# Latent attention with its no-position heads and rotary parts laid out apart, and rotary tables made inside the second expert stage

## The diff under test

The columns of the query projection are laid out apart: first the 128 columns without position of all eight heads, then the 64 rotary columns of all heads, so that two heads' rotary parts fill 128 rows, and the projection has 12 fills of 128 rows where it had 16. The 64 rotary key columns stand twice in the input projection; the turning matrix is 128 by 128, and the turned query parts are two matmuls instead of four. The rotated key is written into two tiles that are zero in one half of their rows, and a head's rotary score product runs over 128 rows against the tile of its half. The first sum of squares stands ahead of the fourth input tile, the turned key stands among the query fills, and the matmuls of zeros around them are gone (12 in the first attention alone, 5 in each). Scores are kept negated, so that VectorE takes a minimum and no negation is needed. The tables are made in the last pass of the second expert stage, two after each of its first two experts, and the positions are loaded in that stage; its gated products use another buffer than those of the first expert stage. The diff, cut to its core:

```diff
-    mswap = np.zeros((P, 64), f)
-    for r in range(64):
-        if r < 32:
+    mswap = np.zeros((P, P), f)
+    for r in range(P):
+        if r % 64 < 32:
             mswap[r + 32, r] = -1.0
         else:
             mswap[r - 32, r] = 1.0
-    causal = np.stack([np.where(t[None] <= (qc * P + row)[:, None], 0.0, NEG) for qc in range(TC)], axis=1)
+    causal = np.stack([np.where(t[None] <= (qc * P + row)[:, None], 0.0, -NEG) for qc in range(TC)], axis=1)
...
+    def key_part_twice(m):
+        m = np.asarray(m)
+        return np.concatenate([m, m[:, -64:]], axis=1)
+
+    def heads_apart(m):
+        m = np.asarray(m).reshape(-1, 8, 192)
+        return np.concatenate([m[:, :, 0:P].reshape(-1, 8 * P), m[:, :, P:192].reshape(-1, 8 * 64)], axis=1)
+
...
-                f = fills(p + "qup", [0, 1, 2, 3] * 4)
+                f = fills(p + "qup", [0, 1, 2, 3] * 3)
                 us[1].used = f[-1].full
-                fills(p + "qrot", [4, 5] * 2)
+                fills(p + "qrot", [4, 5])
...
-        rope_x, rope_k = region(W + 4096, [N]), region(W + 4352, [N])
-        pos_i = region(W + 4608, [N]).bitcast(I32)
-        pos_f = region(W + 4864, [N])
-        ml_const = region(W, [576])
-        ml_swap = ml_const[:, 0:64]
-        ml_causal = ml_const[:, 64:576].rearrange("p (q k) -> p q k", q=TC)
-        ml_s = region(W + 576, [4, N])
-        ml_rows = region(W + 576, [2, 512])
-        ml_pT = region(W + 1600, [2, 2, N])
+        pos_f, rope_k = region(19456, [N]), region(19712, [N])
+        pos_i = rope_k.bitcast(I32)
+        ml_const = region(W, [640])
+        ml_swap = ml_const[:, 0:P]
+        ml_causal = ml_const[:, P:640].rearrange("p (q k) -> p q k", q=TC)
+        ml_s = region(W + 640, [4, N])
+        ml_pT = region(W + 1664, [2, 2, N])
+        ml_km = region(W + 2688, [2, N])
...
-        ml_qpe = region(W + 7424, [8, N])
-        ml_qt = region(W + 9472, [8, N])
+        ml_qpe = region(W + 7424, [4, N])
+        ml_qt = region(W + 9472, [4, N])
...
                 for m, f in enumerate(plan[p + "lat"]):
-                    rows = P if m < 3 else 64
                     f.open(pe)
                     for q in range(KC):
                         if m == 0 and q % 2 == 0:
                             plan[p + "norm"][q // 2].free.wait(pe)
-                        mm = nc.tensor.matmul(PS[0:rows, f.bank, 0:N], w[:, q, m * P:m * P + rows], uT[:, q, 0:N],
+                        mm = nc.tensor.matmul(PS[:, f.bank, 0:N], w[:, q, m * P:(m + 1) * P], uT[:, q, 0:N],
                                               start=(q == 0), stop=(q == KC - 1))
                     mm.then_inc(f.full.sem, 1)
-                if j == 0:
-                    plan[p + "ms"][0].open(pe)
-                    fill_time(plan[p + "ms"][0], 12)
-                stat_pe(pe, c, 2, plan[p + "ms"][0], N)
+                    if m == 2:
+                        stat_pe(pe, c, 2, plan[p + "ms"][0], N)
                 stat_pe(pe, c, 1, plan[p + "ms"][1], N)
 
-                f = plan[p + "kper"][0]
-                f.open(pe)
-                fill_time(f, 5)
-                pe.wait_ge(S("ml_const"), 16 * (j + 1))
-                plan[p + "lat"][3].free.wait(pe)
-                nc.tensor.matmul(PS[0:64, f.bank, 0:N], ml_swap[0:64, :], ml_kpe[0:64, :], start=True, stop=True)\
-                    .then_inc(f.full.sem, 1)
+                def turned_key():
+
+                    f = plan[p + "kper"][0]
+                    f.open(pe)
+                    pe.wait_ge(S("ml_const"), 16 * (j + 1))
+                    plan[p + "lat"][3].free.wait(pe)
+                    nc.tensor.matmul(PS[:, f.bank, 0:N], ml_swap, ml_kpe, start=True, stop=True)\
+                        .then_inc(f.full.sem, 1)
+
+                def turned_pairs(r):
+
+                    f = plan[p + "qrot"][r]
+                    plan[p + "qup"][2 * r].free.wait(pe)
+                    plan[p + "qup"][2 * r + 1].free.wait(pe)
+                    f.open(pe)
+                    nc.tensor.matmul(PS[:, f.bank, :], ml_swap,
+                                     ml_qpe[:, 2 * r:2 * r + 2, :].rearrange("p h t -> p (h t)"),
+                                     start=True, stop=True).then_inc(f.full.sem, 1)
 
                 w = wview(us[1], 2)
                 us[1].landed.wait(pe)
                 plan[p + "lat"][0].free.wait(pe)
                 plan[p + "lat"][1].free.wait(pe)
-                for h in range(8):
-                    for part, (o, rows) in enumerate(((0, P), (P, 64))):
-                        f = plan[p + "qup"][2 * h + part]
-                        f.open(pe)
-                        for q in range(2):
-                            mm = nc.tensor.matmul(PS[0:rows, f.bank, 0:N], w[:, q, h * 192 + o:h * 192 + o + rows],
-                                                  ml_qlat[:, q, :], start=(q == 0), stop=(q == 1))
-                        mm.then_inc(f.full.sem, 1)
+                for n, f in enumerate(plan[p + "qup"]):
+                    if n == 6:
+                        turned_key()
+                    if n in (8, 10):
+                        turned_pairs(n // 2 - 4)
+                    o = (8 + n if n < 4 else n - 4) * P
+                    f.open(pe)
+                    for q in range(2):
+                        mm = nc.tensor.matmul(PS[:, f.bank, 0:N], w[:, q, o:o + P], ml_qlat[:, q, :],
+                                              start=(q == 0), stop=(q == 1))
+                    mm.then_inc(f.full.sem, 1)
 
...
-                def turned_pair(r):
-
-                    f = plan[p + "qrot"][r]
-                    plan[p + "qup"][4 * r + 1].free.wait(pe)
-                    plan[p + "qup"][4 * r + 3].free.wait(pe)
-                    f.open(pe)
-                    nc.tensor.matmul(PS[0:64, f.bank, :], ml_swap[0:64, :],
-                                     ml_qpe[0:64, 2 * r:2 * r + 2, :].rearrange("p h t -> p (h t)"),
-                                     start=True, stop=True).then_inc(f.full.sem, 1)
-
                 for m, f in enumerate(plan[p + "kvup"]):
-                    if m in (2, 4, 6, 8):
-                        turned_pair(m // 2 - 1)
...
-                    nc.tensor.matmul(PS[:, f.bank, 0:width], ml_qpe[0:64, h, qc * P:(qc + 1) * P],
-                                     ml_kpe[0:64, 0:width], start=False, stop=True).then_inc(f.full.sem, 1)
+                    nc.tensor.matmul(PS[:, f.bank, 0:width], ml_qpe[:, h // 2, qc * P:(qc + 1) * P],
+                                     ml_km[:, h % 2, 0:width], start=False, stop=True).then_inc(f.full.sem, 1)
...
+                if l:
+                    act.wait_ge(S("moe_hi"), 4 * l + 2 * ns)
+                    act.wait_ge(S("moe_lo"), 4 * l + 2 * ns)
+                    act.dma_start(pos_i, a["positions_2"].to_broadcast([P, N])).then_inc(S("pos"), 16)
+                with act.Fori(1, 4 - l) as it:
                     for j in range(4):
                         expert_act(j, it)
+                if l:
+                    for j in range(4):
+                        expert_act(j, 3)
+                        if j == 1:
+                            for r in range(4):
+                                act.wait_ge(S("tab_arg"), r + 1)
+                                nc.scalar.activation(rope_tab[:, r, :], rope_tab[:, r, :], ACT.Sin).then_inc(S("tab"), 1)
...
-                if j == 0:
-                    for r in range(4):
-                        act.wait_ge(S("tab_arg"), r + 1)
-                        nc.scalar.activation(rope_tab[:, r, :], rope_tab[:, r, :], ACT.Sin).then_inc(S("tab"), 1)
-                    log_exp_tables()
...
-                copy_act(act, lat[3], ml_kpe[0:64, :], PS[0:64, lat[3].bank, 0:N])
-                for h in range(8):
-                    f = plan[p + "qup"][2 * h]
-                    copy_act(act, f, ml_qn[:, h, :], PS[:, f.bank, 0:N])
-                    f = plan[p + "qup"][2 * h + 1]
-                    copy_act(act, f, ml_qpe[0:64, h, :], PS[0:64, f.bank, 0:N])
+                copy_act(act, lat[3], ml_kpe, PS[:, lat[3].bank, 0:N])
+                for n, f in enumerate(plan[p + "qup"]):
+                    copy_act(act, f, ml_qpe[:, n, :] if n < 4 else ml_qn[:, n - 4, :], PS[:, f.bank, 0:N])
...
-                    nc.scalar.activation(ml_s[:, i2 % 4, 0:width], ml_s[:, i2 % 4, 0:width], ACT.Exp,
+                    nc.scalar.activation(ml_s[:, i2 % 4, 0:width], ml_s[:, i2 % 4, 0:width], ACT.Exp, scale=-1.0,
...
-            plan["moe1_combine"][-1].free.wait(act)
-            act.dma_start(pos_i, a["positions_2"].to_broadcast([P, N])).then_inc(S("pos"), 16)
...
+            def rope_args(r):
+
+                if r == 0:
+                    dve.wait_ge(S("pos"), 16)
+                    ch.do(V_.tensor_copy(pos_f, pos_i))
+                ch.do(TS(rope_tab[:, r, :], pos_f, invf[:, r // 2:r // 2 + 1], None, ALU.mult))
```

(60 more changed lines are left out.)

## The computation

```python
MLA_HEADS, MLA_Q_RANK, MLA_KV_RANK, MLA_NOPE, MLA_ROPE, MLA_V = 8, 256, 128, 128, 64, 128

def rope_tables(positions, dim):
    inv_freq = ROPE_BASE ** (-jnp.arange(0, dim, 2, dtype=jnp.float32) / dim)
    ang = positions.astype(jnp.float32)[..., None] * inv_freq
    return jnp.cos(ang)[:, :, None, :], jnp.sin(ang)[:, :, None, :]

def mla_mixer(h, positions, w_in, q_norm, kv_norm, w_q_up, w_kv_up, w_out):
    b, s, _ = h.shape
    q_lat, kv_lat, k_pe = jnp.split(h @ w_in, [MLA_Q_RANK, MLA_Q_RANK + MLA_KV_RANK], axis=-1)
    cos, sin = rope_tables(positions, MLA_ROPE)
    q = (rms_norm_2(q_lat, q_norm) @ w_q_up).reshape(b, s, MLA_HEADS, MLA_NOPE + MLA_ROPE)
    q_nope, q_pe = jnp.split(q, [MLA_NOPE], axis=-1)
    q = jnp.concatenate([q_nope, apply_rope(q_pe, cos, sin)], axis=-1)
    kv = (rms_norm_2(kv_lat, kv_norm) @ w_kv_up).reshape(b, s, MLA_HEADS, MLA_NOPE + MLA_V)
    k_nope, v = jnp.split(kv, [MLA_NOPE], axis=-1)
    k_pe = apply_rope(k_pe[:, :, None, :], cos, sin)
    k = jnp.concatenate([k_nope, jnp.broadcast_to(k_pe, (b, s, MLA_HEADS, MLA_ROPE))], axis=-1)
    o = blocked_causal_softmax(q, k, v, (MLA_NOPE + MLA_ROPE) ** -0.5)
    return o.reshape(b, s, MLA_HEADS * MLA_V) @ w_out
```

## Where the time went without the edit

| what | value |
|---|---|
| time, median of 3 runs | 2794.3 us (2793.15 to 2794.65) |
| span of the profiled execution | 2794.9 us |
| TensorE (PE) busy | 2576.1 us, 92% |
| VectorE (DVE) busy | 1361.0 us, 49% |
| ScalarE (ACT) busy | 982.2 us, 35% |
| chain that ended last | PE 69%, DMA 21%, DVE 5%, ACT 3%, issue 2% |
| HBM read | 793.64 MB, 284 GB/s over the span |

### Its profile

One profiled execution on the slowest core, in us unless ns is written; L12 is line 12 of the kernel. 1 busy time (PEld: TensorE's weight loads), 2 busy tenths in 40 slices (PEclk: granted clock), 3 DMA queues, 4 the chain that ended last, 5 costly groups with the idle time before them and its releaser, 6 DMA issues.

```text
span 2794.9 us, 35049 instructions
## 1 busy us (share of the span) xinstructions
PE 2576.1 (92%) x13483; PEld 1709.3 (61%) x13483; DVE 1361.0 (49%) x2340; ACT 982.2 (35%) x1810; POOL 25.9 (1%) x47
## 2 busy tenths in 40 slices
PE   8999987777899999877789999999999999999999
PEld 5656432222465553222235789878989988985887
DVE  3884100001276520000015787668787468865776
ACT  4224210010121320000014645566555456544544
POOL 0000000000000000000000000000000000000000
PEclk9999999999999999999999999999999999999999
DMA  8883799999955469999992486617866427852242
GB/s 356 335 371 118 329 420 428 429 428 428 428 211 206 176 276 426 427 428 428 429 427 89 177 336 269 245 61 274 323 253 274 151 120 289 343 219 91 91 183 102
DMA packets 59505, 796.32 MB, mean 285 GB/s; under 512 B 8636, under 2 KB 9916, under 8 KB 10748
## 3 DMA queue, kind: packets, MB, share of 16 engines
q1 hardware_dynamic: 55664, 790.13, 69.0%
q10 hardware_dynamic: 3724, 4.59, 0.5%
HBM read 793.64 MB, written 1.05 MB: 284 GB/s over the span
## 4 chain that ended last, share of the span: by engine, by line
PE 69%; DMA 21%; DVE 5%; ACT 3%; issue 2%; ACTq 0%; POOL 0%; SPq 0%; DVEq 0%; POOLq 0%
PE banks L2208 12%; PE banks L2226 10%; DMA ring<-in_t_up 8%; DMA ring<-in_t_down 7%; PE banks L1593 6%; PE banks L950 6%; DMA ring<-in_t_gate 5%; PE banks L963 5%; PE banks L1664 4%; PE banks L1611 3%; PE banks L2220 2%; PE banks L1710 2%; PE banks L1449 1%; PE banks L1806 1%; PE banks L705 1%
## 5 line engine op out<-in xcount | busy, mean ns | idle before, releaser
L1593 PE MATMUL banks<-ring,arena 128*64 128x512 f32 x1920 | 433.0, 596 | 105.4 <-DMA ring<-in_t_up 53.1
L2927 DVE TENSOR_TENSOR arena<-arena,banks 128x512 f32<-128x512 f32 x32 | 22.0, 688 | 785.7 <-PE banks L1593 785.7
L1593 PEld LDWEIGHTS banks<-ring,arena 128*64 128x64 f32 x1920 | 139.7, 137 | 394.3 <-issue 264.8
L3444 DVE TENSOR_TENSOR ring_lo<-ring,w_hi 128x1024 fp32r<-128x1024 f32 x256 | 312.8, 1223 | 130.7 <-ACT w_hi L2697 128.4
L2697 ACT CAST w_hi<-ring 128x1024 fp32r<-128x1024 f32 x256 | 268.4, 1053 | 268.3 <-PE banks L2208 155.1
L2226 PE MATMUL banks<-u_pair,w_hi 128*128 128x256 f32 x1536 | 277.2, 283 | 1.3 <-DVE u_pair L1234 1.3
L2362 ACT COPY arena<-banks 32x512 f32 (+1 forms) x96 | 55.3, 576 | 547.2 <-PE banks L1611 546.5
L2226 PEld LDWEIGHTS banks<-u_pair,w_hi 128*128 128x128 f32 x1536 | 240.1, 192 | 3.5 <-ACT arena L1204 2.8
L1611 PE MATMUL banks<-ring,arena 128*64 128x512 f32 x896 | 202.8, 597 | 26.4 <-DVE arena L2929 13.2
L2226 PE MATMUL banks<-u_pair,ring_lo 128*128 128x256 f32 x768 | 217.3, 283 | 0.0
L2208 PE MATMUL banks<-ring_lo,ffn_h_hi 128*128 128x512 f32 x512 | 199.4, 389 | 0.0
(11 more groups left out here) (416 smaller groups left out, 4342.0 us busy)
## 6 DMA issues: line engine op xcount, KB each, us to landing
ring<-in_t_ffn SPq DMA_DIRECT2D x64, 2048.0 KB, 7.8
ring<-in_t_gate SPq DMA_DIRECT2D x60, 2048.0 KB, 30.3
ring<-in_t_up SPq DMA_DIRECT2D x60, 2048.0 KB, 30.4
ring<-in_t_down SPq DMA_DIRECT2D x56, 2048.0 KB, 27.7
ring<-in_t_ada_dots SPq DMA_DIRECT2D x48, 2048.0 KB, 9.7
ring<-in_t_ada SPq DMA_DIRECT2D x24, 2048.0 KB, 17.4
ring<-in_t_ret_in SPq DMA_DIRECT2D x12, 2048.0 KB, 9.0
arena<-in_t_down SPq DMA_DIRECT2D x8, 2048.0 KB, 40.2
```

Of the source, the lines that this page charges most:

```text
L1593: mm = nc.tensor.matmul(PS[64 * h:64 * h + 64, f.bank, :], x_cur[:, b, k, :], wview(u, 4)[:, k % 4, h * 512:(h + 1) * 512], start=(k == 0) ...
L3444: TT(w_lo, w, w_hi[:, n % 4].bitcast(F32), ALU.subtract).then_inc(S("ffn_w_lo"), 1)
```

## Expected

The prediction took TensorE to bound both latent attention stages, broken by one dependent run before the queries. Savings of 12.3 + 4.7 + 1.7 + 1.4 = 20.1 us gave 2774.2 us, range 2767 to 2782 us.

## On the chip

Change in run time: -1.2%.

| | before | after |
|---|---|---|
| time, median of 4 runs | 2794.18 us (2793.15 to 2794.65) | 2761.76 us (2758.66 to 2762.87) |
| ratio | | 0.988, 95% interval 0.9868 to 0.9891 |
| span of the profiled execution | 2794.9 us | 2761.1 us |

The kernel is 32.4 us faster; 20.1 us were forecast. First the page after: the busy times (behind them the counts), and VectorE's product in the experts, which answers to the earlier trace rows.

A forecast was written before the change was run, and what follows sets the result against it.

The forecast's parts named there:

- Query and rotation matmuls: Both latent attentions: four query fills fewer (4.1 us) and two rotation matmuls fewer (2.0 us) each, 12.3 us in all.
- the prediction's first step: Query projection: 16 fills in 16.55 us priced at 1.03 us each, so 12 fills save 4.1 us a stage.
- Score matmuls over 128 rows should cost as before.: Score products in both attentions: running over 128 rows was to leave their cost unchanged.
- one VectorE step less per tile: Score tiles in both attentions: one small VectorE step less was to give about 0.5 us a stage.
- The gap ahead of the queries: Between input projection and queries: gaps of 6.9 and 3.9 us shrink to 2.2 us, returning 4.7 and 1.7 us.
- the positions' load: The load and its issue ahead of ScalarE's entry squares were to give perhaps 0.4 us.
- Tables under the experts' weight loads: Last expert pass: tables of about 13 us, split in two, fit VectorE's 24.5 us idle before products and cost nothing.
- The opposite case: Experts: table work delays products and weight slots, about 13 us twice over, giving 2800 us; slower was given 0.02.

## Review

### Why the kernel got faster by more than was forecast

**The main cause.** Two latent attentions became 12.5 us shorter each between their first query matmul and the output projection, 63.06 to 50.51 us in the first. Less than half of that is work taken away: four query fills at 0.87 us and two rotation matmuls at 0.86 us are 5.2 us a stage. The largest part, 6.5 us a stage, is that all matmuls there now have the full 128 by 128 form, so that no change between tile forms is left. When the kernel before had its query fills only reordered, eight of 128 columns and then eight of 64, its query projection fell from 16.55 to 14.15 us with the same matmuls, and the kernel from 2794.1 to 2790.7 us: 0.17 us for each change of tile form. When the changed kernel ran its rotary score product over 64 rows again, its score pipeline grew from 27.80 to 30.10 us and the kernel took 2767.1 us. The account of the 34.4 us that the traces show, both stages together:

| cause | gain | from |
|---|---|---|
| no changes of form in the query, key, value and rotation matmuls | 8.4 us | query 16.55 less 16 at 0.87 us, key tiles 4.24 to 3.45 us, four rotations 1.00 to 0.86 us, values 3.63 to 3.43 us |
| none in the score pipeline | 4.6 us | 2.30 us a stage with 64 rows put back |
| fills and rotations that are gone | 10.4 us | 5.2 us a stage |
| one VectorE step less per score tile | 2.6 us | what is left of 3.60 us a stage |
| ahead of the queries: tables elsewhere, statistics earlier | 8.5 us | 6.60 + 2.75 us, less 0.43 us twice for the turned key, which went among the queries |

For the key, value and rotation matmuls no run puts the changes of form back alone. Their share is read from the traces: 1.55 us a stage for nine changes, again 0.17 us each.

**Query and rotation matmuls, forecast 12.3 us.** Direction right, size wrong: here the prediction's first step failed. It divided the query projection's 16.55 us by 16 fills and took 1.03 us as the price of a fill, then 1.00 us as that of a rotation, and let all the others stay as they were. Of the 1.03 us, 0.17 us was the change of form, which the 12 fills that stay also lost, and so did the key and value tiles that no line of the diff touches. The stretch from the first query matmul to the last value tile gained 8.95 us a stage (28.42 to 19.47 us) although the turned key was added to it: 9.4 us like for like, against 6.1 us.

**"Score matmuls over 128 rows should cost as before."** This is the sentence that was wrong outright. Over 128 rows, half of them zero, a product on 128 columns took 0.22 us where it took 0.41 us over 64 rows, and the turning behind it 0.22 where it took 0.37 us. Together with the VectorE step the pipeline gained 3.6 us a stage, against a forecast of 0.5 us for the one VectorE step less per tile. That step was also priced too low: put back alone into the changed kernel, it made the pipeline 1.7 us longer, as VectorE's work then lay on the chain in every round; the total of 2762.8 us does not stand clear of the changed kernel's.

**The gap ahead of the queries, forecast 4.7 us in the first attention and 1.7 us in the second, and 0.4 us for the positions' load.** Right in kind, with one misreading: the prediction saw matmuls nearly throughout on the chain of waits, but in the first attention it ran for 22.6 us through the positions' load and the tables (1461.58 to the last sine at 1484.17 us), beside the matmuls. With the turned key counted on both sides the gain was 6.2 and 2.3 us. Of the 6.2 us, 0.8 us came before the input projection, which began 19.96 us after the last down product and not 20.79 us; with the positions' load and the tables put back it was 20.81 us. In the second attention the new order alone does it, without tables. In the first the move of the tables and the earlier statistics hang together: with the tables put back into the attention, the kernel took 2770.1 us, and its stretch ahead of the queries was 3.3 us longer than in the kernel before. TensorE then stood still for 6.95 us, and the half clock that followed makes 2.1 us of these 3.3 us. No run had the tables moved and the old order kept, so what each of the two is worth stays open. The prediction added the parts as if they were independent.

**Tables under the experts' weight loads.** Right: between the last experts' products on VectorE 18.6 and 18.9 us stayed idle beside the tables, and the products came every 29.3 to 29.4 us with and without them. The opposite case, in which the tables hold up the experts' products and the release of weight slots and the kernel takes 2800 us, did not come. Where the last down product begins differs by up to 3.3 us between the traces (1445.62 to 1448.88 us), with the tables in that stage and without; whether part of this is theirs stays open.

The measured 2761.8 us lay below the range of 2767 to 2782 us because the two large misses, about 6 us each in the traces, went the same way. All of the first and 4.6 us of the second had one source: the price of a matmul was taken from a row in which it stood beside matmuls of another form. The other 1.6 us of the second are the VectorE step.

### What to carry to other kernels

Before dividing a row of matmuls by their number, look at the weight loads beside them: if the loader stops at each change between 128 by 128 and a smaller tile form, the change has a price of its own. Group matmuls of one form, or bring the small ones to the full form with zeros or twice-laid columns, which here made a product cheaper while it read twice the rows. And move a piece of statistics ahead of other matmuls only when what feeds it is free by then; with the tables still in front of it, the same reordering, without the matmuls of zeros, made its stretch longer than before.

### What the runs showed of the hardware

- A change of tile form between float32 matmuls cost TensorE 0.17 us: 16.55 to 14.15 us with 14 changes fewer. It held for columns (128 and 64); for rows, two changes around a 64-row product went with 0.19 us more on it and 0.15 us more on the full matmul behind it. In a row of its own form, a 64-wide fill took no longer than a full one.
- After 6.95 us without matmuls (the changed kernel with the tables back in the attention) TensorE's granted clock was 0.50, the lower level of 1.2 GHz, for the next 3 us (1484 to 1487 us), and the sum of squares took 2.05 us instead of 0.86 us; from 1488 us on it was 1.00 again. The Trainium skill, page "TensorE: Matmul & The Clock Gate", section "What's actually happening", has the slow clock as the default that activity lifts; this trace agrees. In the kernel before, a stretch with matmuls of zeros in the same place (1483.4 to 1490.3 us) kept the clock at 1.00.
